# Feed-forward on eight cores: residual sums over pairs of PSUM banks, with the banks split between up and down projections

## The diff under test

Up projections, the banks of the norm's sums and the sample tile's banks rotate over banks 0 to 3. The eight down projections of a prompt tile use banks 4 to 7 twice, and each bank is released by the sum over its pair. VectorE makes four sums over two neighbouring banks (128 x 2 x 512) where it made eight over one.

```diff
 def pe_ffn_up(l, si):
         if smp:
-            take(("ups", l, si), turn(0, 8), cc0_ok.at(l, si, gs - 1, 1))
+            take(("ups", l, si), turn(0, 4), cc0_ok.at(l, si, gs - 1, 1))
         for j, half, c, q in ffn_chunks(si):
-            ps = up_bank(l, si, j, half) if smp else take(("up", l, si, j, half), turn(0, 8), cc0_ok.at(l, si, j, half))
+            ps = up_bank(l, si, j, half) if smp else take(("up", l, si, j, half), turn(0, 4), cc0_ok.at(l, si, j, half))
...
-                norm_pe(("f", l, t), tl512[t][1], f_sq, turn(0, 8))
+                norm_pe(("f", l, t), tl512[t][1], f_sq, turn(0, 4))
 def pe_ffn_down(l, si):
         if smp:
-            take(("dns", l, si), turn(0, 8), xf_ok.at(l, si, KD - 1))
+            take(("dns", l, si), turn(0, 4), xf_ok.at(l, si, KD - 1))
         for oc in range(KD):
-            ps = bank("dns", l, si)[:, NS * oc:NS * oc + NS] if smp else take(("dn", l, si, oc), turn(0, 8), xf_ok.at(l, si, oc))
+            ps = bank("dns", l, si)[:, NS * oc:NS * oc + NS] if smp else take(("dn", l, si, oc), 4 + oc % 4, xf_ok.at(l, si, oc | 1))
...
 def dve_ffn_down(l, si):
-        for oc in range(KD):
+        for oc in range(0, KD, 2):
             if g > 0:
-                dve.wait_ge(xf_ok.at(l, si - NTF, oc))
-            dve.wait_ge(dn_ok.at(l, si, oc))
-            dve(V.tensor_tensor(x[:, oc, s0:s0 + n], x[:, oc, s0:s0 + n], bank("dn", l, si, oc)[:, :n], ALU.add)).then_inc(*xf_ok.done(l, si, oc))
+                dve.wait_ge(xf_ok.at(l, si - NTF, oc + 1))
+            dve.wait_ge(dn_ok.at(l, si, oc + 1))
+            pair = psum[:, 4 + oc % 4:6 + oc % 4, :n]
+            dve(V.tensor_tensor(x[:, oc:oc + 2, s0:s0 + n], x[:, oc:oc + 2, s0:s0 + n], pair, ALU.add)).then_inc(*xf_ok.done(l, si, oc + 1))
```

More of the change, by code:

```diff
@@ L517, in pe_ffn @@
             if t is not None:
-                norm_pe(("y", t), tl512[t][1], f_sq, turn(0, 8))
+                norm_pe(("y", t), tl512[t][1], f_sq, turn(0, 4))
     def act_ffn(l):
```

## The program it belongs to

```python
def conv_ffn(h, w_up, conv_w, conv_b, w_down, prev):
    up = h @ w_up                                   # 1024 -> 5632
    ext = jnp.concatenate([prev.astype(up.dtype), up], axis=1)
    c = conv_b + conv_w[0] * ext[:, 0:L]
    for j in range(1, CONV_W):                      # CONV_W = 3
        c = c + conv_w[j] * ext[:, j:j + L]
    a, b = jnp.split(c, 2, axis=-1)
    y = (jax.nn.silu(a) * b).astype(h.dtype)
    return y @ w_down, ext[:, L:]                   # 2816 -> 1024
# in each of the two layers, after the mixer and the cross-attention:
h = rms_norm(x, p['norm_ffn'][l])
ff, conv_state = conv_ffn(h, ...)
x = x + ff
```

## Baseline

| | before |
|---|---|
| time, median of 3 runs | 2496.4 us (2491.18 to 2502.91) |
| profiled execution, its time / its span | 2492.74 us / 2490.9 us |
| TensorE (PE) busy | 2102.4 us, 84% |
| VectorE (DVE) busy | 1812.8 us, 73% |
| ScalarE (ACT) busy | 1358.6 us, 55% |
| up projections, L487, TensorE | 638.8 us busy, 16.6 us idle just before |
| down projections, L506, TensorE | 331.1 us busy, 20.4 us idle just before |
| residual sums, L611, VectorE | 233.4 us busy, 384 of them |

### Its profile

One profiled execution on the slowest core, in us unless ns is written; L12 is line 12 of the kernel. 1 busy time (PEld: TensorE's weight loads), 2 busy tenths in 40 slices (PEclk: granted clock), 3 DMA queues, 4 the chain that ended last, 5 costly groups with the idle time before them and its releaser, 6 DMA issues.

```text
span 2490.9 us, 39033 instructions; the slowest of 8 cores (2480.2 to 2490.9 us)
## 1 busy us (share of the span) xinstructions
PE 2102.4 (84%) x14772; PEld 1138.7 (46%) x14772; DVE 1812.8 (73%) x3258; ACT 1358.6 (55%) x2572; POOL 537.2 (22%) x1205
## 2 busy tenths in 40 slices
PE   3778764668898899999988888895899899999994
PEld 2556532324444344444434565664444344444441
DVE  3566689975444899999994656654435699999996
ACT  3676652253433865666545656553434656655665
POOL 1344320001110221222221232221111212222211
PEclk9888885678999999999997999997999999999996
DMA  9212200126997312330325211206889403302104
GB/s 187 62 51 52 51 5 1 26 39 98 163 117 108 54 16 36 51 52 1 60 48 94 60 51 60 60 18 109 139 126 139 69 1 52 51 9 44 26 1 151
DMA packets 157372, 158.19 MB, mean 64 GB/s; under 512 B 9328, under 2 KB 128512, under 8 KB 157184
## 3 DMA queue, kind: packets, MB, share of 16 engines
q0 software_dynamic: 97296, 101.25, 28.1%
q1 hardware_dynamic: 59888, 54.45, 7.5%
HBM read 228.90 MB, written 28.02 MB: 103 GB/s over the span
## 4 chain that ended last, share of the span: by engine, by line
PE 59%; DVE 20%; ACT 10%; issue 5%; DMA 3%; POOL 2%; DVEq 0%; SPq 0%; POOLq 0%; ACTq 0%
PE bank L487 18%; PE bank L1261 9%; PE bank L506 8%; PE bank L870 5%; PE bank L1022 5%; PE bank L1663 4%; PE bank L1306 3%; DVE s_cc L584 2%; DVE s_x L611 2%; PE bank L334 2%; DVE s_cc L586 2%; DVE s_x_h L342 1%; DVE s_c_S L1401 1%; ACT s_x_sq L316 1%; ACT s_f_sq L316 1%
## 5 line engine op out<-in xcount | busy, mean ns | idle before, releaser
L487 PE MATMUL bank<-s_f_h,s_wup 128*128 128x512 bf16 (+1 forms) x3520 | 638.8, 342 | 16.6 <-DVE s_x L611 14.2
L487 PEld LDWEIGHTS bank<-s_f_h,s_wup 128*128 128x128 bf16 x3520 | 295.3, 98 | 354.2 <-DVE s_x L611 16.8
L553 ACT COPY s_ext<-bank 128x512 f32<-128x512 f32 (+1 forms) x440 | 221.8, 504 | 232.2 <-PE bank L487 232.1
L506 PE MATMUL bank<-s_yb,s_wdn 128*128 128x512 bf16 (+1 forms) x1760 | 331.1, 345 | 20.4 <-ACT s_cc L556 18.8
L556 ACT ACTIVATE s_cc<-bank,s_cb,s_cw 128x512 f32<-128x512 f32 (+1 forms) x440 | 313.0, 713 | 0.0
L584 DVE SCALAR_TENSOR_TENSOR s_cc<-s_ext,s_cw,s_cc 128x512 f32<-128x512 f32 (+1 forms) x440 | 287.0, 652 | 21.0 <-ACT s_cc L556 18.8
L586 DVE SCALAR_TENSOR_TENSOR s_cc<-s_ext,s_cw,s_cc 128x512 f32<-128x512 f32 (+1 forms) x440 | 289.7, 658 | 15.5
L451 POOL COPY s_tail<-s_ext 128x2 f32<-128x2 f32 x352 | 123.6, 351 | 642.5 <-ACT s_ext L553 640.7
L506 PEld LDWEIGHTS bank<-s_yb,s_wdn 128*128 128x128 bf16 x1760 | 148.3, 98 | 194.4 <-ACT s_cc L556 27.2
L611 DVE TENSOR_TENSOR s_x<-s_x,bank 128x512 f32<-128x512 f32 x384 | 233.4, 679 | 0.0
L564 ACT ACTIVATE s_sa<-s_cc 128x512 f32<-128x512 f32 (+1 forms) x220 | 122.2, 556 | 135.6 <-DVE s_cc L586 134.9
(11 more groups left out here) (414 smaller groups left out, 3354.0 us busy)
## 6 DMA issues: line engine op xcount, KB each, us to landing
s_wup<-ffn_up POOLq DMA_DIRECT2D x20, 1024.0 KB, 13.6
s_x_kt<-kTc POOLq DMA_DIRECT2D x32, 512.0 KB, 19.5
s_x_vt<-vc POOLq DMA_DIRECT2D x32, 512.0 KB, 17.2
s_wdn<-ffn_dn POOLq DMA_DIRECT2D x10, 1024.0 KB, 20.2
s_x<-xT SPq DMA_DIRECT2D x8, 1024.0 KB, 27.0
s_wkv<-wkv POOLq DMA_DIRECT2D x8, 1024.0 KB, 22.6
s_c_sl<-st_gla SPq DMA_DIRECT2D x32, 256.0 KB, 3.0
gla_s<-s_c_sl SPq DMA_DIRECT2D x32, 256.0 KB, 2.2
```

What stands on the lines that cost most here:

```text
L487: i = pe(T.matmul(ps[:, :n], f_wup[r][:, k, half, 128 * j:128 * j + 128], f_h[ti][:, k, :], start=(k == 0), stop=(k == KD - 1)))
L506: i = pe(T.matmul(ps[:, :n], f_wdn[r][:, j, 128 * oc:128 * oc + 128], f_yb[si % 2][:, j, :n], start=(j == 0), stop=(j == gs - 1)))
L553: act(A.copy(ev[:, :, 2:L + 2], pv)).then_inc(*ext_ok.done(l, si, j, half))
```

## Measured

The kernel now needs 7.4% more time.

The changed kernel takes 2679.4 us (median of 4 runs, 2676.65 to 2682.6) against 2493.79 us before (4 runs): ratio 1.0739, 95% interval 1.0718 to 1.0761, so 7.4% or about 185 us slower. The forecast was 2585 us, with 2612 us as its upper end. On the chip on which three of the experiments ran, one half of the cores ran up to 2% longer in nearly every run, whatever the kernel, so for these three the slowest core of the other half is compared with that of the kernel before on the same half, over the runs in which that half was undisturbed.

A forecast was written before the change was run, and what follows sets the result against it. TensorE was taken to bound the feed-forward stages. Waits of 92 us in full tiles plus 13 us in two-chunk groups, less some 15 us of merged waits, gave net 90 us, about 2586; predicted 2585 us, range 2550 to 2612.

The forecast's parts named there:

- What limits the stage, and how late the sums are: Feed-forward stages: TensorE sets the pace at 20.7 us a full tile; VectorE takes 19.64 us, its sums starting 4.48 us late.
- The pair saves nothing that counts: VectorE's down sums: four paired sums take about 4.6 us, saving about 0.28 us a tile on an engine not the limit.
- The up side loses nothing with four banks: Up projections: four banks are 6.9 us of TensorE's work and ScalarE frees them sooner, so no loss.
- TensorE stands still 2.3 us, in every full tile.: After four down banks (3.45 us) TensorE waits for the first paired sum, ending at 5.7 us; 40 tiles, 92 us.
- the two-chunk groups: Last group of each layer: VectorE's some 12.3 us becomes about 13.9 against TensorE's 10.4; 8 tiles times 1.6, 13 us.
- The term that was missing: Down projections after the wait: the forecast's sum has no entry for a lower clock there.
- the older waits that go: TensorE's waits on the sums in the kernel before: some 15 us of them merge into the new waits.

## Afterwards

### Why the direction was right and the size too small

The forecast was 2585 us (2550 to 2612), about 90 us slower than before; the changed kernel took 2679.4 us, 185 us slower. The main cause of the loss: with four banks for eight down results, TensorE must wait in the middle of every prompt tile's down projections until VectorE, which is still busy with the convolution, has summed the first pair. In the changed kernel these 48 waits are 160 us of idle time, and behind most of them TensorE's clock is at half, which makes the down matmuls 67 us longer (on one core 397.1 us busy against 330.2). Some older waits went in return: the idle time ahead of down projections was 18.7 us, that ahead of up projections fell from 16.7 to 9.7 us and that ahead of the norm's matmuls from 21.7 to 9.1. These three kinds of matmul together give 193 us (122 idle, 71 busy), and the two feed-forward stages of this core grew by 187.

That late sums on split banks are the cause, and not the pairing by itself, was shown three ways. The split of the banks with single sums was 5.1% slower than the kernel before. Paired sums on eight shared banks were not slower. The changed kernel with its first two sums made before the end of the convolution was 2.0% slower in place of 7.4%. The pair does add to the loss once the banks are split: a wait then ends after a sum of 1.22 us and not of 0.68, which is the step from 5.1% to 7.4%, about 53 us.

**What limits the stage, and how late the sums are.** Right. The forecast had TensorE at the limit, with VectorE 1.1 us a tile faster but starting its sums 4.48 us after the down projections. In the changed kernel an ordinary tile's first sum starts 4.48 us into the down projections, and the fifth down projection begins at 5.75 us (5.7 was forecast).

**The pair saves nothing that counts.** Right. With paired sums and the eight banks shared, four sums took 4.61 us in place of 4.86 (the forecast was a saving of 0.28 us), and the kernel took 2493.8 us against 2492.4.

**The up side loses nothing with four banks.** Nearly right: 9.7 us of idle time before up projections in the changed kernel, 7.9 of it for banks that ScalarE had still to read, and less in all than the 16.7 us before. With the sums made earlier and the split kept, the up projections took 642.1 us busy and the time was 2.0% over the kernel before.

**"TensorE stands still 2.3 us, in every full tile."** This step failed in part: it held for the ordinary tile alone (2.13 us measured). The forecast took one pair of neighbouring tiles for all. Behind the sample tile, whose up projections give VectorE only 1.9 us, the wait is about 4 us; in the first tile of a group it is 2.77; in the first steps of a layer up to 8.25. The 40 full tiles (those with four chunks) wait 125 us in all, not 92. The eight tiles of the two-chunk groups wait 35 us; the forecast had 13.9 us a tile against 10.4 of TensorE's work, 3.5 us of wait each, 28 us. In the first layer such a tile took 14.2 us before the clock fell.

**The term that was missing.** This is the step that failed most: the sum had the wait but not what the wait does to the clock. It took the down projections after the wait at the 0.216 us a matmul of a stage with granted clock 1.00. Behind 30 of the 40 waits in full tiles the granted clock was at 0.50 (1.2 GHz) for about 3 us, and 16 matmuls took 5.0 to 6.5 us where 3.63 is full speed. That is 55 us, and with the two-chunk groups 67 us in all. With ten extra matmuls in the wait, so that TensorE worked through it, the waits were as long (161 us of idling and filling), the down matmuls took 344 us busy, and the time was about 53 us shorter. The Trainium skill, page "TensorE: Matmul & The Clock Gate", section "HAM oscillation — how this bites in real kernels", describes a loop of a burst of matmuls, a wait of about 3 to 5 us for a DMA and a burst at half clock. Here the wait is for another engine, and the trace agrees that half clock follows: behind all 80 waits of 4.0 to 4.3 us on the eight cores, but also behind 71 of 136 waits of 2.13 us.

**The range.** Its upper end allowed 27 us over the forecast. The time came out 94 us over it; the missing clock term (67 us) and the undersized waits of the full tiles (33 us) are 100 us. That the rest of the sum nearly closes is luck: the two-chunk groups were entered at 13 us and their waits are 35, the older waits that go were entered at 15 us and are 38, and the two misses cancel.

What is left open is a part of the clock: of two waits of the same 2.13 us one was followed by half clock and the next was not, and no run isolated what decides it. The length of the wait matters: with single sums on the split banks the ordinary wait was 1.60 us, and behind none of 68 such waits were the matmuls slower.

### What to carry to other kernels

How far the fast engine may run ahead is a resource like any other. Before splitting a shared rotation of banks, take from the timeline how late the consumer starts on the first result, and compare it with the producer's time to fill the banks it will have (3.45 us here, against 5.7 us until the first was free). Look at the odd step too, here the short sample tile, because the consumer's lag is larger behind it (a wait of about 4 us against 2.13). When a forecast puts waits of 2 us or more into a stream of matmuls that ran at full clock, it has to price some of the matmuls after them at half clock as well: here that was 0.4 us for each us waited (67 us on 160). If banks must be split, move the consumer's first reads earlier; that alone took back 134 of 185 us here, with the paired sums and the split in place, and it still left the kernel 2.0% slower than with the eight banks shared.

### What the runs showed of the hardware that was not expected

- A wait of only 2.13 us was enough, in about half of the cases (71 of 136), for the granted clock to go from 1.00 to 0.50 for about 3 us, and one of 1.60 us in none of 68; in the kernel before, the same stage ran at 1.00 with TensorE 99.72% busy.
- A sum over two neighbouring PSUM banks (128x1024) takes 1.216 us, and in a row each one adds about 1.13 us (2.35 us for two), against 0.679 and 0.60 us for one bank: the saving is about 0.07 us a pair, 0.25 us for the four of a tile.
- Less waiting can pay twice: single sums on the split banks, against paired ones, cut the waits by 25 us and the busy time of the down matmuls by 29 us more (397.1 to 368.0 us, one core of each).
